# Where two sums over contraction slices are made: VectorE adds, then one TensorE product of ones

**Profile.** The page is one execution under the profiler, slowest core; times in us unless marked ns, Lnnn a source line. Parts: engine busy times, 40 slices in busy tenths (PEclk is TensorE's granted clock), DMA queues, the critical chain, the costliest instruction groups (busy, mean ns, idle before and its releaser), DMA issues.

```text
span 514.8 us, 9057 instructions; the slowest of 8 cores (512.1 to 514.8 us)
## 1 busy us (share of the span) xinstructions
PE 490.9 (95%) x3512; PEld 458.7 (89%) x3512; DVE 358.6 (70%) x666; ACT 282.6 (55%) x552; POOL 38.0 (7%) x52
## 2 busy tenths in 40 slices
PE   3999999999999999999899999999999999989995
PEld 1669999999999999999899999889989898879983
DVE  1568789787787876889966886565545444567675
ACT  3345485756645566567798757344433344634462
POOL 1000042000000000059600000000000000000000
PEclk9999999999999999999999999999999999989998
DMA  7999983896999999425596820000000000699402
GB/s 215 316 332 318 314 290 129 249 303 186 274 261 272 289 273 302 150 82 164 160 255 209 231 90 1 1 1 0 3 1 1 0 1 1 179 316 350 137 1 82
DMA packets 24370, 86.75 MB, mean 169 GB/s; under 512 B 2950, under 2 KB 3207, under 8 KB 23816
## 3 DMA queue, kind: packets, MB, share of 16 engines
q1 hardware_dynamic: 24328, 86.17, 55.0%
HBM read 83.02 MB, written 3.15 MB: 167 GB/s over the span
## 4 chain that ended last, share of the span: by engine, by line
PE 70%; DVE 13%; DMA 7%; ACT 4%; SPq 3%; issue 2%; DVEq 0%; ACTq 0%
PE psum L1505 19%; PE psum L1509 19%; PE psum L1506 19%; DMA raw_b<-in_xt 4%; DVE w_lo L747 4%; DMA raw<-in_xt 3%; PE psum L1701 3%; DVE lat L1197 2%; DVE ang L1189 2%; PE psum L1685 2%; PE psum L1683 2%; ACT w_hi L840 1%; SPq L658 1%; PE psum L1614 1%; PE psum L1806 1%
## 5 line engine op out<-in xcount | busy, mean ns | idle before, releaser
L1505 PE MATMUL psum<-h_lo,w_hi 128*128 128x256 f32 (+1 forms) x472 | 118.6, 288 | 0.0
L1506 PE MATMUL psum<-h_hi,w_hi 128*128 128x256 f32 (+1 forms) x472 | 117.3, 283 | 0.0
L747 DVE TENSOR_TENSOR w_lo<-raw,w_hi 128x1024 fp32r<-128x1024 f32 (+1 forms) x58 | 74.1, 1278 | 22.2 <-ACT w_hi L840 21.9
L1505 PEld LDWEIGHTS psum<-h_lo,w_hi 128*128 128x128 f32 x472 | 89.1, 189 | 0.0
L1506 PEld LDWEIGHTS psum<-h_hi,w_hi 128*128 128x128 f32 x472 | 88.9, 188 | 0.0
L1509 PE MATMUL psum<-h_hi,w_lo 128*128 128x256 f32 (+1 forms) x472 | 67.6, 285 | 0.8 <-DVE w_lo L747 0.8
L840 ACT ACTIVATE w_hi<-raw 128x1024 fp32r<-128x1024 f32 (+1 forms) x58 | 60.2, 1039 | 11.6 <-PE psum L1509 7.6
L1509 PEld LDWEIGHTS psum<-h_hi,w_lo 128*128 128x128 f32 x472 | 61.6, 188 | 1.2 <-DVE w_lo L747 1.2
L1022 ACT ACTIVATE pt_hi<-psum 128x512 fp32r<-128x512 f32 (+3 forms) x38 | 21.1, 554 | 52.4 <-PE psum L1701 52.4
L1388 DVE TENSOR_REDUCE row_max<-psum 128x1 f32<-128x512 f32 (+3 forms) x40 | 24.4, 610 | 32.0 <-PE psum L1685 19.5
L747 DVE TENSOR_TENSOR w_lo<-raw_b,w_hi 128x1024 fp32r<-128x1024 f32 (+1 forms) x28 | 33.6, 1203 | 12.5 <-ACT w_hi L840 12.3
(11 more groups left out here) (277 smaller groups left out, 1103.9 us busy)
## 6 DMA issues: line engine op xcount, KB each, us to landing
raw<-in_w SPq DMA_DIRECT2D x45, 512.0 KB, 6.0
raw_b<-in_w SPq DMA_DIRECT2D x22, 512.0 KB, 6.6
ada_raw<-in_wada SPq DMA_DIRECT2D x16, 512.0 KB, 17.0
raw<-in_xall SPq DMA_DIRECT2D x10, 512.0 KB, 6.3
raw_f<-in_mo SPq DMA_DIRECT2D x8, 512.0 KB, 16.6
raw_f<-in_wo SPq DMA_DIRECT2D x8, 512.0 KB, 8.0
raw<-in_xt SPq DMA_DIRECT2D x7, 512.0 KB, 19.6
raw_b<-in_wada SPq DMA_DIRECT2D x6, 512.0 KB, 6.7
```

Of the source, the lines that this page charges most:

```text
L747: return eng.tensor_tensor(out_, x, hi.bitcast(F32), ALU.subtract)
L1505: pe.matmul(out_, a[0], b[1], start=start, stop=False)
L1506: pe.matmul(out_, a[0], b[0], start=False, stop=False)
```

**Timings so far.**

- time, median of 3 runs: 520.0 us (516.73 to 520.06)
- the profiled execution's own time: 516.56 us
- its span on the slowest core: 514.8 us (all cores 512.1 to 514.8)
- granted TensorE clock, mean of each core: 0.994 to 0.998
- PE busy: 490.9 us, 95%
- VectorE busy: 358.6 us, 70%
- ScalarE busy: 282.6 us, 55%
- DMA moved: 86.75 MB, mean 169 GB/s

**Task.**

```python
shift, scale, gate = jnp.split(c @ w_ada[l] + b_ada[l], 3, axis=-1)
h = rms_norm(x, g_pre[l]) * (1.0 + scale[:, None, :]) + shift[:, None, :]
proj = h @ w_in[l]
(a_v, a_b, a_c, a_z, q_lat, kv_lat, k_rope, b_z, gate_a, gate_b) = jnp.split(proj, SPLIT_POINTS, axis=-1)
q  = rms_norm(q_lat, g_q)  @ w_uq       # needs the sum of q_lat's squares over 384 columns
kv = rms_norm(kv_lat, g_kv) @ w_ukv     # kv_lat: 256 columns, k_rope: 64 columns
```

**Modification.** VectorE first adds the slices up, so that TensorE makes one product with the matrix of ones for `qss` and one for all 320 columns of `kvb`. The three `kvb` units become one, behind round 4. VectorE's `b_bc` (eight 128x128 operations in round 1) is gone; in its place `key_bias` makes two operations (256 and 64 columns) for each of eight slices, two slices in each `b` of rounds 0 to 3, and two additions of squares go into `v` of round 0.

```diff
 def _plan():
-        if 1 <= i <= KL + 1:
-            _unit("kvb", i - 1)
+        if i == KD // 2:
+            _unit("kvb", 0)
 ScalarE
                 elif kind == "kvb":
-                    cols, _, width = latent_columns(i)
                     act.wait_ge(p_full, n + 1)
-                    free(act.activation(kv_bias[:, cols], bank(n)[:, 0:width], ACT.Copy), n)
+                    free(act.activation(kv_bias[:], bank(n)[:, 0:KVW], ACT.Copy), n)
 VectorE
+            def key_bias(k):
+
+                whole = bias_acc[:, 0:KV_LORA].rearrange("p (a n) -> p a n", a=KL), bias_acc[:, KV_LORA:]
+                if k:
+                    dve.wait_ge(bb_ready, 2 * k)
+                for acc, (raw, _) in zip(whole, key_columns(k)):
+                    if k:
+                        ins = dve.scalar_tensor_tensor(out=acc, in0=raw, scalar=ada[:, k:k + 1], in1=acc, op0=ALU.mult, op1=ALU.add)
+                    else:
+                        ins = dve.tensor_scalar(acc, raw, ada[:, 0:1], None, ALU.mult)
+                    ins.then_inc(bb_ready, 1)
...
                 if kind == "v":
-                    if i == 1:
-
-                        for k in range(KD):
-                            ins = dve.tensor_scalar(b_bc[:, k, :], ones[:], ada[:, k:k + 1], None, ALU.mult)
-                        ins.then_inc(bb_ready, 1)
+                    if i == 0:
+
+                        for k in range(KQ):
+                            wait_free(dve, unit("qlat", k))
+                        dve.tensor_tensor(q_sq[:, 0, :], q_sq[:, 0, :], q_sq[:, 1, :], ALU.add).then_inc(qs_sum, 1)
+                        dve.wait_ge(qs_sum, 1)
+                        dve.tensor_tensor(q_sq[:, 0, :], q_sq[:, 0, :], q_sq[:, 2, :], ALU.add).then_inc(qs_sum, 1)
...
                 elif kind == "b":
+                    if i < KD // 2:
+                        for k in range(2 * i, 2 * i + 2):
+                            key_bias(k)
                     dve.wait_ge(p_full, n + 1)
 TensorE
                 elif kind == "qss":
-                    for k in range(KQ):
-                        wait_free(pe, unit("qlat", k))
-                        ins = pe.matmul(o[:, 0:OWN], ones[:], q_sq[:, k, :], start=k == 0, stop=k == KQ - 1)
+                    pe.wait_ge(qs_sum, KQ - 1)
+                    ins = pe.matmul(o[:, 0:OWN], ones[:], q_sq[:, 0, :], start=True, stop=True)
...
                 elif kind == "kvb":
-                    _, part_i, width = latent_columns(i)
-                    x = kw_raw[:, part_i]
-                    pe.wait_ge(bb_ready, 1)
-                    for k in range(KD):
-                        ins = pe.matmul(o[:, 0:width], b_bc[:, k, :], x[:, k * width:(k + 1) * width], start=k == 0,
-                                        stop=k == KD - 1)
+                    pe.wait_ge(bb_ready, 2 * KD)
+                    ins = pe.matmul(o[:, 0:KVW], ones[:], bias_acc[:], start=True, stop=True)
```

More of the change, by code:

```diff
@@ L456, in build @@
         diag = at("diag", R - 6, [KD, P])
-        b_bc = at("b_bc", R + 74, [KD, P])
+        bias_acc = at("bias_acc", R + 74, [KVW])
         iota_f = at("iota_f", R + 78, [P])
@@ L533, in build @@
         qs_step = sem("qs_step")
+        qs_sum = sem("qs_sum")
         qs_root = sem("qs_root")
@@ L778, in key_level @@
                 pool.wait_ge(st_step, 5)
-                wait_free(pool, unit("kvb", KL))
+                wait_free(pool, unit("kvb", 0))
                 pool.tensor_tensor(lat_r[:], lat_r[:], r_tok[:].unsqueeze(2).to_broadcast([P, SB, ROPE]), ALU.mult)\
@@ L1285, in _ @@
                     newton(r_tok[:], st_t[:, 1, :], st_t[:, 0, :], st_step, 1)
-                    wait_free(dve, unit("kvb", KL))
+                    wait_free(dve, unit("kvb", 0))
                 elif kind == "ga" and i == 1:
```

**After the run.** Faster: a run takes 1.5% less time than it did.

| | before | with the change |
|---|---|---|
| time, median, first runs | 518.87 us (516.73 to 520.06, 4 runs) | 510.86 us (510.34 to 527.14, 4 runs) |
| the profiled execution's own time | 516.56 us | 510.79 us |
| its span on the slowest core | 514.8 us | 509.0 us |
| mean span of the eight cores | 513.65 us | 507.5 us |
| PE busy, of the slowest core | 490.9 us | 485.2 us |

Ratio 0.9853, 95% interval 0.9808 to 0.9898: faster by 1.5% in these runs. The 527.14 us is one execution in which two cores were granted a clock of 0.94, and the ratios of this document leave such executions out. The two profiled executions lie 5.8 us apart, and so do their spans. PE's busy time fell by 5.6 us in the mean of the eight cores (489.8 to 484.2 us), and VectorE's rose by about 3.0 us on each.

A forecast was written before the change was run, and what follows sets the result against it. TensorE, busy without a gap from 95 to 200 us, was taken to bound the kernel; 5.2 us gained, less 0.3 us and 0.2 to 0.5 us, was written as 4.5 to 5 us, giving 515.2 us, range 510.8 to 518.5.

The forecast's parts named there:

- TensorE bounds the kernel here, and time taken out moves all that follows: From 95 to 200 us TensorE is busy without a gap, so time removed there should move everything after it.
- The products give 5.0 - 0.5 + 0.7 = 5.2 us: In `kvb` and `qss`: three units of 1.70 us go, one of 0.5 us comes, `qss` saves 0.7 us.
- VectorE takes 4.7 us more, which seldom reaches TensorE; 0.3 us allowed: Over four rounds, sixteen operations and two additions replace `b_bc`; low weight parts made two tiles ahead should hide them.
- The allowance: 0.3 us of TensorE time for the 1.5 us of VectorE work in each `b`, which should seldom reach TensorE.
- The rival of the prediction: Early rounds: VectorE delays low weight parts and loads, TensorE waits over 6 us beyond its gain, 522 us; over-1%-slower chance 0.05.
- 0.2 to 0.5 us lost later because the loads must come sooner: Later in the kernel, DMA engines already 0.97 busy must deliver loads sooner, which may lose 0.2 to 0.5 us.
- 515.2 us, and most likely within 1%: Whole kernel: 515.2 us; chances 0.40 faster by over 1%, 0.55 within 1%, 0.05 slower by over 1%.

The follow-up runs named there:

- the second set: The changed kernel, no edit, timed again beside 15 executions of the kernel before: 510.32 us against 515.52 us, ratio 0.990.

**Why the kernel became faster, and by how much the prediction missed.**

The main cause of the measured outcome: TensorE runs through this part of the kernel without a gap, and the change takes 5.7 us of plain float32 products out of its list. The stage, the time from the first `qss` product to VectorE's first operation that reads `kv_bias`, fell from 121.0 to 115.3 us on all eight cores, the profiled executions fell from 516.56 to 510.79 us, and everything behind took 282.5 to 284.3 us as before. With the squares alone the stage fell by 0.8 us (ratio to before 0.9981), with the shift's product alone by 4.9 us (ratio 0.9902), and the two together give the 5.7.

The prediction's steps, in turn:

- **TensorE bounds the kernel here, and time taken out moves all that follows.** Held: TensorE was busy 51.00 of 51 us from 95 to 146 us before and after, at a clock of 1.00, and the 5.7 us are all there at the end.
- **The products give 5.0 - 0.5 + 0.7 = 5.2 us.** That is 5.0 us for the three `kvb` units taken out, less 0.5 for the new one, plus 0.7 saved in `qss`. The mechanism was right, the size 0.5 us low. The cost of a group of products was read up to the start of the next product's record, which the profile sets too early behind a float32 group. Read one product later, a `kvb` unit is 1.78 us, not 1.70, and `qss` saved 0.86, not 0.7. The 64-column unit was thought perhaps cheaper and is not: 1.79 us. The 0.5 us for the new `kvb` was right (0.53). The Trainium skill, in "TensorE: Matmul & The Clock Gate", section "LDWEIGHTS (loading the stationary operand)", puts a weight load in ns at its number of columns over 1.2, which is 107 ns for 128 columns. If the loads set the pace, 16 instructions take 1.7 us, an estimate from that figure; the trace is near it, at 1.79 us with 64 columns streamed and 1.78 us with 128. (The record of one load is 189 ns long; the records overlap, and follow each other at 0.11 us.)
- **VectorE takes 4.7 us more, which seldom reaches TensorE; 0.3 us allowed.** The work was close: 6.6 us of new operations less 1.65 us is 5.0 us, by single records. An addition of squares took 0.42 us. The Trainium skill, in "VectorE: DVE Perf Modes", section "The TRN2 errata", gives (columns + 151) / 0.96 ns for a float32 addition, thus 424 ns for 256 columns, an estimate from it, and the trace agrees, at 419 and 424 ns. The allowance was not needed: with the sum cut to one slice of eight, which takes 5.3 us of VectorE work out, the stage is again 115.3 us. But the reasons given, that VectorE idles 10 us in 51 and works two tiles ahead, were weaker than they sounded, and that nothing was lost was a near thing. With the change VectorE was busy 6.83 to 6.89 of every 7 us from 116 to 137 us, and the second low part of round 3 was ready 0.2 us before TensorE used it, against 4.4 us before the change; with the sum done twice TensorE waited 2.1 us for a low weight part and the stage grew by 2.8 us on half of the cores and 4.3 us on the other half. The rival of the prediction, VectorE delaying the weights, is thus a real mechanism, and the change stops just short of it.
- **0.2 to 0.5 us lost later because the loads must come sooner.** This step failed. None was lost. From 146 to 200 us the loads moved 300 GB/s at a share of 0.97, where they had moved 281 at 0.97, TensorE had no new wait, and from the stage to the end the cores took as long as before. That the DMA engines were 0.97 busy did not mean that they could move no more.
- **515.2 us, and most likely within 1%.** The sum's own terms do not quite give its net: 5.2 - 0.3 - 0.2 to 0.5 is 4.4 to 4.7 us, and 4.5 to 5 was written and 4.8 used. Forecast was a gain of 4.8 us from 520.0; measured were 8.0 us between the first medians (518.87 and 510.86), 5.8 us between the profiled executions and 5.2 us (515.52 to 510.32, ratio 0.990, interval 0.9874 to 0.9926) in the second set. The point was 4.3 us too high: 0.9 us is gain that the sum had missed or had given away (5.7 against 4.8), and the other 3.4 us are that the three runs of before (median 520.0) lay above most later runs of the same kernel. That 510.86 us still falls inside the range, by 0.06 us at its lower end (510.8), is luck. The outcome thought likeliest, within 1%, is not what the first runs show (0.985); the second set lies on that line (0.990). The first ratio is larger than the traces can explain by the change. What made the first runs of before differ among themselves stays open; one later execution of the same kernel, at 519.73 us, had two cores at a granted clock of 0.972 and 0.977, and the cores of the first runs are not on record.

One rival to the count of products was that the units themselves cost, by the passage from split products to plain float32 and back. With the product of ones made in three units in place of one, the stage grew by 0.2 us in all, and in the timeline each unit of two instructions took 0.23 us, where two instructions of the long units of before took 0.22. Next to nothing is left for the unit itself.

**What to carry to other kernels.**

Where TensorE has no gap, count a sum over contraction slices by its instructions: with a stationary operand of ones the slices may be added elsewhere first, and each plain float32 instruction taken out was worth 0.11 us at 64 or 128 columns and 0.215 us at 256. Ask of the engine that takes the work over not only how idle it is over the whole part, but how full each short stretch becomes; to find its margin, read in the timeline how long its results lie ready before they are used (here 4.4 us before and 0.2 us after), or run the new work twice. And set a gain beside a stage measured within the trace, which agreed to 0.1 us on eight cores, where the medians of two sets of runs moved it between 5.2 and 8.0 us.

**What was not expected of the hardware.**

- A float32 product with 64 columns took as long as one with 128 (16 instructions in 1.79 and 1.78 us). TensorE's float32 groups showed hardly any fixed cost: six instructions of 256 columns took 1.29 us and two 0.43 us, and two of 128 columns 0.23 us where sixteen took 1.78 us.
- After one wait of 2.1 to 2.2 us, in a part where TensorE was otherwise full, its granted clock fell on some cores and not on others, in the same execution. With the sum done twice all cores had that wait near 134 us. Two of them in the stretch from 134 to 138 us, core 0 and then core 1 (columns as before; the clock is the last number but two):

```profile
core 0: us, PE busy (x) PEld busy (x) DVE busy (x) ACT busy (x) POOL busy (x), PEclk, DMA share, GB/s
...
134.00:138.00 4.00, 3.56 (x16) 3.56 (x17) 3.95 (x8) 1.73 (x4) 0.00 (x0) 0.57 0.89 269
...
core 1: us, PE busy (x) PEld busy (x) DVE busy (x) ACT busy (x) POOL busy (x), PEclk, DMA share, GB/s
...
134.00:138.00 4.00, 4.00 (x34) 4.00 (x34) 3.90 (x9) 1.37 (x2) 0.00 (x0) 1.00 0.85 210
```

  Cores 0, 2, 3 and 4 were granted 0.57 to 0.78 there (a mix of full speed, 2.4 GHz, and half, 1.2 GHz), cores 1, 5, 6 and 7 held 1.00. The first four are those whose stage took 119.5 to 119.6 us, the others those with 118.0 to 118.1: the stretch at the lower clock cost them 1.5 us on top of the wait.
